# Moving the low halves of 27 of 48 output-projection weight tiles from GpSimd to VectorE in a two-layer encoder kernel

## The diff under test

The low halves of tiles 9 to 14, 21 to 30 and 37 to 47 are made by VectorE, with the same instruction and the same waits. GpSimd keeps tiles 0 to 8, 15 to 20 and 31 to 36, and waits for VectorE's count wherever it takes over. VectorE's new instructions stand in its program order ahead of the end-of-pass work of their pass; in the third pass the sixteen `h1_low` stand two by two behind the low halves of tiles 40 to 47.

```diff
+    DVE_LOWS = tuple(range(9, 15)) + tuple(range(21, 31)) + tuple(range(37, 48))
...
         for n in range(OE_TILES):
-            split_low(oe_tile(n))
+            if n not in DVE_LOWS:
+                if n - 1 in DVE_LOWS:
+                    pool.wait_ge(S("w_low"), W_OE + n)
+                split_low(oe_tile(n))
+        pool.wait_ge(S("w_low"), W_F)
         split_low(tile_no(W_F, 1, 0))
...
+        def split_low(n):
+
+            w = oe_tile(n)
+            dve.wait_ge(S("w_high"), times(w, 1, 1))
+            dve.wait_ge(S("p_chunk"), times(w, 3, -3))
+            dve.wait_ge(S("w_low"), times(w, 1, 0))
+            tt(WL[:, slot(w), :, :], WRAW[:, slot(w), :, :], WH[:, slot(w), :, :].bitcast(f32), ALU.subtract) \
+                .then_inc(S("w_low"), 1)
+
         for p in range(PASSES):
-            if p == 2:
-                for i in range(16):
-                    h1_low(i)
+            for n in DVE_LOWS:
+                if n // OE_K == p:
+                    split_low(n)
+                    if p == 2 and n >= 40:
+                        h1_low(2 * (n - 40))
+                        h1_low(2 * (n - 40) + 1)
             o_scaled(3 * p)
             o_scaled(3 * p + 1)
```

## The computation

```python
def even_layer(x, g_pre, g_post, w_in, w_out, ...):
    h = rmsnorm(x, g_pre)
    proj = jnp.einsum('bld,de->ble', h, w_in)
    ...
    ya, v_rows = gmlp_branch(u, v, za, ws, bs, gv)
    yb, s_fin, new_ctx = ssd_branch(zb, xbc, dt_raw, ...)
    o = jnp.einsum('ble,ed->bld', jnp.concatenate([ya, yb], axis=-1), w_out)   # (1056 x 2048) @ (2048 x 1024)
    return x + rmsnorm(o, g_post), v_rows, s_fin, new_ctx

def odd_layer(x, g_pre, ...):
    h = rmsnorm(x, g_pre)
    ...
```

## Baseline

| what | value |
|---|---|
| median of 3 executions | 1730.26 us (1728.84 to 1731.2) |
| profiled execution, its own time | 1730.59 us |
| span of its trace | 1728.8 us |
| granted TensorE clock, mean | 0.972 of full speed |
| TensorE busy | 1608.8 us, 93% |
| VectorE busy | 809.0 us, 47% |
| ScalarE busy | 669.3 us, 39% |
| GpSimd busy | 467.3 us, 27% |
| low halves on GpSimd (WL<-WRAW,WH), whole kernel | 134 times, median 2.392 us |
| high halves on ScalarE (WH<-WRAW), whole kernel | 134 times, median 1.057 us |

### Profiler output for the unedited kernel

One profiled execution on the slowest core, in us unless ns is written; L12 is line 12 of the kernel. 1 busy time (PEld: TensorE's weight loads), 2 busy tenths in 40 slices (PEclk: granted clock), 3 DMA queues, 4 the chain that ended last, 5 costly groups with the idle time before them and its releaser, 6 DMA issues.

```text
span 1728.8 us, 27205 instructions
## 1 busy us (share of the span) xinstructions
PE 1608.8 (93%) x9832; PEld 1487.1 (86%) x9832; DVE 809.0 (47%) x1730; ACT 669.3 (39%) x1219; POOL 467.3 (27%) x265
## 2 busy tenths in 40 slices
PE   5899999998999999988989799999999999997996
PEld 5899999998998999867857688989888898885895
DVE  5745776674883122633023633433344343434426
ACT  6433332332224232533334444444454444445311
POOL 1113443451212121344554121211222121124120
PEclk8999999999999999999999899999999999998998
DMA  4121222112102111253434456524241332301003
GB/s 140 39 64 55 67 78 70 54 42 77 37 16 73 37 36 61 68 204 135 133 135 86 63 156 57 56 55 64 37 71 42 56 55 53 70 31 50 25 28 100
DMA packets 143172, 120.01 MB, mean 69 GB/s; under 512 B 9811, under 2 KB 129269, under 8 KB 143117
## 3 DMA queue, kind: packets, MB, share of 16 engines
q1 hardware_dynamic: 141916, 114.93, 28.5%
q10 hardware_dynamic: 1200, 4.33, 0.6%
HBM read 100.58 MB, written 18.66 MB: 69 GB/s over the span
## 4 chain that ended last, share of the span: by engine, by line
PE 77%; DVE 8%; issue 6%; ACT 5%; POOL 2%; DMA 1%; SPq 0%; ACTq 0%; POOLq 0%; DVEq 0%
PE PB L659 71%; PE PB L663 6%; DVE NRML L1571 2%; POOL WL L555 1%; ACT WH L1129 1%; ACT SB L1535 1%; ACT JUNK L1351 1%; ACT L1135 1%; ACT L1465 1%; DVE O L1578 1%; DMA XS<-in_x_prompt_dram 0%; ACT NRMH L1129 0%; DVE FROW L1571 0%; DMA nf_rows<-NFROW 0%; DVE X L1578 0%
## 5 line engine op out<-in xcount | busy, mean ns | idle before, releaser
L659 PE MATMUL PB<-HH,WH 128*128 128x352 f32 x2064 | 687.0, 333 | 26.4 <-ACT FROW L1129 6.6
L659 PE MATMUL PB<-HH,WL 128*128 128x352 f32 x2064 | 668.4, 324 | 0.0
L659 PE MATMUL PB<-HL,WH 128*128 128x352 f32 x2064 | 668.0, 324 | 0.0
L555 POOL TENSOR_TENSOR WL<-WRAW,WH 128x1024 fp32r<-128x1024 f32 x134 | 326.6, 2438 | 774.6 <-ACT WH L1129 774.6
L659 PEld LDWEIGHTS PB<-HH,WH 128*128 128x128 f32 x2064 | 392.3, 190 | 43.9 <-issue 32.0
L659 PEld LDWEIGHTS PB<-HL,WH 128*128 128x128 f32 x2064 | 393.8, 191 | 0.0
L659 PEld LDWEIGHTS PB<-HH,WL 128*128 128x128 f32 x2064 | 392.2, 190 | 0.0
L1129 ACT ACTIVATE WH<-WRAW 128x1024 fp32r<-128x1024 f32 x134 | 141.3, 1055 | 123.5 <-PE PB L659 92.7
L1535 ACT ACTIVATE SB<-SB,small 128x128 f32<-128x128 f32 (+8 forms) x72 | 53.9, 748 | 81.7 <-DVE small L1575 81.6
L659 PE MATMUL PB<-PT,VTOK 128*128 128x128 f32 (+2 forms) x624 | 81.6, 274 | 0.1
L659 PEld LDWEIGHTS PB<-PT,VTOK 128*128 128x128 f32 (+1 forms) x624 | 78.2, 191 | 1.0 <-issue 0.2
(11 more groups left out here) (245 smaller groups left out, 2174.3 us busy)
## 6 DMA issues: line engine op xcount, KB each, us to landing
WRAW<-in_w_out_even_dram SPq DMA_DIRECT2D x48, 512.0 KB, 3.4
WRAW<-in_w_in_even_dram SPq DMA_DIRECT2D x44, 512.0 KB, 3.8
WRAW<-in_w_in_odd_dram SPq DMA_DIRECT2D x32, 512.0 KB, 8.5
ACSB<-acs_rows SPq DMA_DIRECT2D x16, 528.0 KB, 4.9
NFB<-nf_rows SPq DMA_DIRECT2D x8, 656.0 KB, 3.8
XS<-in_x_prompt_dram SPq DMA_DIRECT2D x8, 512.0 KB, 5.6
X<-in_x_prompt_dram SPq DMA_DIRECT2D x8, 512.0 KB, 8.1
x_rows<-X ACTq DMA_DIRECT2D x8, 512.0 KB, 3.7
```

The source lines that it names most:

```text
L555: pool.tensor_tensor(WL[:, slot(w), :, :], WRAW[:, slot(w), :, :], WH[:, slot(w), :, :].bitcast(f32), ALU.subtract).then_inc(S("w_low"), 1)
L659: return pe.matmul(out, lhsT, rhs, start=start, stop=stop)
```

## A guess before measuring

The prediction took TensorE to bound this stage, with matmuls mostly following one another without a gap. 1730.3 - 2.3 + 17 = 1745 us, plus 1 us for the clock, gave 1746 us, range 1740 to 1756.

## Measured

New time over old: 1.0135, so slower.

The changed kernel takes 1753.1 us (median of 4 executions, 1751.3 to 1756.8) where the kernel before took 1730.4 us: a ratio of 1.0135, 95% interval 1.0117 to 1.0153, or 22.7 us more. The profiled execution is the longest of the four: 1756.8 us, with a span of 1755.0 us.

What follows compares the result with a forecast made beforehand.

Steps and rivals of the forecast that it cites:

- the price of a wait: Third pass, tiles 41 to 47: each was forecast to cost TensorE 2.4 us, with nothing behind them absorbing it.
- the clock: TensorE, idle a third of each of tiles 41 to 47, may get a lower clock in places: +1 us.
- the gain at tile 14: Start of tile 14: 1.1 us from its faster low half, as much from loads starting sooner, together about -2.3 us.
- The cause: Tiles 41 to 47: VectorE's program order puts the low half behind an h1_low needing the previous tile's last transpose; +17 us.
- The length of a wait: Tiles 41 to 47: rounding 0.58, h1_low 0.62, low half 1.22 us plus hand-overs of about 0.1 us: 2.4 us.
- The term of 17 us: Tiles 41 to 47: seven tiles each pay a TensorE wait of 2.4 us, +17 us.
- No gain elsewhere: Outside tile 14, GpSimd's low halves are ready before TensorE wants them, so a faster one is worth nothing.
- The other side: Low halves of tiles 41 to 47 do not wait on transposes: about 1726 us; faster by over 0.2% given 0.04.

## Review

### Why the prediction was right, and where its terms were off

The prediction was 1746 us, within 1740 to 1756; the time is 1753.1 us. Direction and cause were right, but the rise was forecast at 16 us and is 22.7 us. Three terms carry the difference, and all three erred to the same side: the price of a wait (2.2 us too low), the clock (some 3 us too low) and the gain at tile 14 (some 1.3 us too high).

1. **The cause: right.** The forecast said that VectorE, running in program order, would hold the low half of each of tiles 41 to 47 behind an h1_low (the low half of a transposed block) whose input TensorE makes after its last matmul of the tile before. The changed kernel's trace shows exactly seven such waits, 17.2 us in all, where the kernel before has TensorE busy without a gap through the same seven tiles, 33.7 us. With only the order turned round (low half of the next tile first, h1_low behind it), and all 27 low halves still on VectorE, the kernel took 1730.5 us, 0.9992 of the kernel before (0.9983 to 1.0002). That is the main cause of the measured outcome: without the waits nothing of the 22.7 us is left. With four of the seven waits the loss was 11.9 us.

2. **The length of a wait: right; its price: too low.** The forecast was 2.4 us for each, and the trace has 2.46 us. But a tile with its wait took 7.56 us against 4.82 us without, 2.74 us more. Matmuls overlap in the trace: they start 0.23 us apart though each takes 0.39 us. Where the stream stops, the last one's drain and the slower start of the first (0.33 us to its successor) are paid as well, 0.28 us for each wait. The term of 17 us should have been 7 x 2.74 = 19.2 us.

3. **The clock: direction right, size far off.** The forecast gave 1 us to a lower granted clock. In the profiled execution TensorE's matmuls ran 0.43 us apart, with a granted clock of 0.50, for about 3 us in each of three of the seven tiles, which cost 4.6 us. With eight useless matmuls put into each wait the granted clock over the seven tiles was 1.00 instead of 0.91, every matmul kept its pace, and the stretch took 52.8 us instead of 57.5. That kernel took 1750.4 us, 18.9 us more than the kernel before in the same comparison, which is 7 x 2.7: the waits alone. The rest of the rise, 22.7 - 18.9 = 3.8 us, is then the clock. This size is less firm than the cause: the intervals of the two times overlap (20.2 to 26.5 us and 15.9 to 21.6 us more than before), and the traces are of one execution each. The Trainium skill, TensorE: Matmul & The Clock Gate, section The HAM clock gate, says that TensorE's clock is set by how busy the engine has been recently and knows two levels, 1.2 and 2.4 GHz; the traces agree (half speed in parts with idle time, full speed with the same waits filled). The profile before, to which the forecast pointed, had a larger price in it: behind the one wait of 7.9 us for tile 14, 24 matmuls took 7.7 us where 5.6 us is their pace.

4. **The gain at tile 14: forecast 2.3 us, about 1 us is likely.** The forecast took 1.1 us from tile 14's own low half, and as much again because the low half of tile 11, done sooner, would let the loads ahead of tile 14's start sooner. The first part came: 2.36 us fell to 1.24 us. The second came short. Tile 9's low half stands on VectorE behind the last low parts of YA (the projection's input); it was ready 39.3 us behind the projection's first matmul, where GpSimd had it after 38.6 us, and held TensorE for a moment, so that tile 9 ended some 0.4 us later. Tile 11's low half was thus ready only 0.7 us sooner, and tile 14's load took 11.7 to 12.8 us from issue to landing in five traces with this code, against 11.9 us before. In all, tile 14 began 1.0 to 2.0 us sooner, and the slow matmuls behind its long wait, 7.1 to 8.5 us in different executions of the same code against 7.7 us before, moved by as much. With VectorE making only the low halves of tiles 9 to 14 and 21 to 30 the kernel took 0.9995 of the kernel before (0.9985 to 1.0004), that is 0.9 us less with an interval from 2.6 us less to 0.7 us more. Together with the kernel whose order was turned round, 20 executions average 1.1 us less than 19 of the kernel before, with a standard error of 0.4 us.

5. **No gain elsewhere: right.** The low halves of tiles 21 to 30 fell from 2.39 to 1.23 us where TensorE did not wait for them, and nothing came of it. But the forecast's sentence that a low half ends a wait only at tile 14 overlooked two more: in the kernel before TensorE also waits 0.8 and 3.9 us for GpSimd's low halves of tiles 17 and 18, at 793.66 and 802.03 us. The change leaves both tiles to GpSimd, and the 4.7 us stand in the changed kernel's trace too. In the trace of the kernel before:

```profile
793.66 0.51 PE L659 MATMUL PB<-WH,HH 128*128 128x512 f32 x1 [0.79 <-POOL WL L555]
...
802.03 0.50 PE L659 MATMUL PB<-WH,HH 128*128 128x512 f32 x1 [3.92 <-POOL WL L555]
```

6. **The other side did not come.** The forecast's rival was 1726 us, if the seven low halves did not wait for the transposes and only the gain at tile 14 were left. That is what the kernel with the order turned round does, and it took 1730.5 us, not 1726 us.

### What to carry to other kernels

When work moves to another engine, look first at what stands ahead of it in that engine's program, and whether any of it waits for the end of the very step that the new work is to feed: a faster engine is then a slower path. Put the work that the next step needs ahead of the work that reads the last step's output. And price a stop of TensorE at more than its length, here 2.74 us for 2.46 us, plus what the granted clock takes when stops come one behind another.

### What the runs showed of the hardware

- Stops of 2.46 us, one in every 7.6 us, were enough to bring the granted clock to 0.50 for about 3 us at a time, in three of seven tiles of one execution and in two of four of another kernel. With the stops filled with matmuls down to 0.6 us of idle time it stayed at 1.00, in the one execution that was traced.
- VectorE's subtractions of two SBUF tensors hardly advance while GpSimd's subtraction runs. In the changed kernel's own trace four YAL parts (128x288, low parts of the projection's input) take 3.54 us when GpSimd is making the low half of tile 8, and the next four take 1.56 us, at ScalarE's pace, with GpSimd idle:

```profile
744.68 3.54 DVE L1578 TENSOR_TENSOR YAL<-YA,YAH 128x288 fp32r<-128x288 f32 x4 [0.27 <-ACT YAH L1136]
748.75 1.56 DVE L1578 TENSOR_TENSOR YAL<-YA,YAH 128x288 fp32r<-128x288 f32 x4 [0.53 <-ACT YAH L1136]
```

```profile
744.39 2.40 POOL L558 TENSOR_TENSOR WL<-WRAW,WH 128x1024 fp32r<-128x1024 f32 x1 [1.80 <-ACT WH L1136]
```

  The Trainium skill, SBUF — State Buffer, section Who interferes with whom, says that a VectorE instruction with two inputs in SBUF contends with a GpSimd instruction that reads SBUF, that the shared ports are an exclusive lock, and that the order of issue decides who blocks. The rows agree: GpSimd began first, the two overlap for 2.1 us (744.68 to 746.79), and the four parts took 2.0 us more. Here it did not matter to the time, since TensorE did not wait for these parts.
